# Two-layer streaming encoder on eight cores: the first layer's pooling steps moved behind the last four score groups of a round

**Profile.** The page is one execution under the profiler, slowest core; times in us unless marked ns, Lnnn a source line. Parts: engine busy times, 40 slices in busy tenths (PEclk is TensorE's granted clock), DMA queues, the critical chain, the costliest instruction groups (busy, mean ns, idle before and its releaser), DMA issues.

```text
span 1645.4 us, 32286 instructions; the slowest of 8 cores (1622.8 to 1645.4 us)
## 1 busy us (share of the span) xinstructions
PE 1470.9 (89%) x10167; PEld 778.2 (47%) x10167; DVE 940.2 (57%) x2165; ACT 829.5 (50%) x1403; POOL 292.5 (18%) x551
## 2 busy tenths in 40 slices
PE   5788898989898998777899999999999999999983
PEld 2333444444344444333455655555555555555531
DVE  2645555555455554554666666666666666666652
ACT  3445565556555555443454555555545555444521
POOL 2312313131313132120011111111111111101000
PEclk9899999999999999787999999999999999999996
DMA  9737474747374638875234424333334333222232
GB/s 200 116 75 143 109 163 88 162 96 169 78 184 94 148 89 156 267 206 144 72 86 95 97 81 107 89 93 97 88 100 102 79 97 88 82 62 65 60 84 73
DMA packets 206807, 184.42 MB, mean 112 GB/s; under 512 B 160877, under 2 KB 172421, under 8 KB 205874
## 3 DMA queue, kind: packets, MB, share of 16 engines
q1 hardware_dynamic: 186498, 147.55, 34.9%
q0 software_dynamic: 20144, 34.81, 12.4%
HBM read 128.82 MB, written 50.79 MB: 109 GB/s over the span
## 4 chain that ended last, share of the span: by engine, by line
PE 70%; DMA 9%; DVE 9%; issue 5%; ACT 5%; POOL 0%; SPq 0%; DVEq 0%; ACTq 0%; POOLq 0%
PE pD L1563 25%; PE pD L726 11%; PE pD L1542 7%; PE pD L741 6%; PE pD L1573 6%; PE pD L734 4%; DMA mixedT<-att 4%; PE pN L1618 2%; PE pS L789 2%; DVE tA L1045 2%; DMA W<-w0in 2%; PE pS L1605 2%; PE pN L803 2%; DMA x1d<-xq 1%; DMA W<-h 1%
## 5 line engine op out<-in xcount | busy, mean ns | idle before, releaser
L1563 PE MATMUL pD<-W,hTa 128*128 128x512 bf16 (+1 forms) x1152 | 274.1, 389 | 0.5 <-DVE ysb L1091 0.5
L726 PE MATMUL pD<-W 128*128 128x512 bf16 x1024 | 247.1, 394 | 11.6 <-DVE W L1124 11.6
L1563 PE MATMUL pD<-W,hTb 128*128 128x512 bf16 x960 | 230.4, 390 | 0.0
L1180 DVE TENSOR_TENSOR ex<-ex,E 128x512 bf16<-128x512 bf16 (+2 forms) x156 | 74.9, 481 | 213.0 <-ACT ex L954 212.5
L954 ACT ACTIVATE ex<-pS 128x1024 bf16<-128x1024 f32 (+3 forms) x156 | 154.2, 989 | 67.2 <-PE pS L789 64.6
L1563 PEld LDWEIGHTS pD<-W,hTa 128*128 128x128 bf16 (+1 forms) x1152 | 112.9, 100 | 128.3 <-issue 14.1
L726 PEld LDWEIGHTS pD<-W 128*128 128x128 bf16 x1024 | 98.7, 101 | 138.1 <-issue 39.1
L741 PE MATMUL pD<-W,mixedT 128*128 128x512 bf16 x512 | 127.4, 401 | 21.0 <-DMA mixedT<-att 15.5
L1563 PEld LDWEIGHTS pD<-W,hTb 128*128 128x128 bf16 x960 | 94.5, 100 | 104.6 <-issue 9.4
L734 PE MATMUL pD<-W 128*128 128x512 bf16 x544 | 132.2, 390 | 10.1 <-DMA W<-h 6.3
L1573 PE MATMUL pD<-W,outT 128*128 128x512 bf16 (+1 forms) x528 | 131.0, 393 | 10.2 <-DMA outT<-outm 6.0
(11 more groups left out here) (200 smaller groups left out, 2246.5 us busy)
## 6 DMA issues: line engine op xcount, KB each, us to landing
xr<-xp SPq DMA_DIRECT2D x32, 512.0 KB, 5.6
xq<-xp SPq DMA_DIRECT2D x32, 512.0 KB, 5.8
x1d<-xq SPq DMA_DIRECT2D x32, 512.0 KB, 3.7
xr<-x1d SPq DMA_DIRECT2D x32, 512.0 KB, 4.3
xq<-x1d SPq DMA_DIRECT2D x32, 512.0 KB, 4.3
yp<-xq SPq DMA_DIRECT2D x32, 512.0 KB, 2.6
w1b<-w1in POOLq DMA_DIRECT2D x48, 256.0 KB, 5.3
W<-w1b POOLq DMA_DIRECT2D x6, 2048.0 KB, 15.4
```

Source lines behind the costliest of these rows:

```text
L726: i = e.matmul(out=out, lhsT=w[:, kc, c * 128:(c + 1) * 128], rhs=rhs[:, kc, :], start=kc == 0, stop=kc == 7)
L1180: e.tensor_tensor(out=x, in0=x, in1=t, op=ALU.mult).then_inc(*S["v_PT"].tick(s[1:]))
L1563: i = e.matmul(out=ring(s)[0:nt, :], lhsT=hT1(c)[:, kc, 0:nt], rhs=w[:, kc, :], start=kc == 0, stop=kc == 7)
```

**Starting point.**

| | us |
|---|---|
| median of three runs | 1644.33 |
| the runs | 1640.55, 1644.33, 1724.96 |
| time of the profiled execution | 1646.97 |
| span of its slowest core (4) | 1645.4 |
| spans of the other cores | 1622.8 to 1635.9 |
| mean granted TensorE clock, all cores | 0.943 to 0.950 |

**Reference program.**

```
u, q, k, v, gp, ga = split(rmsnorm(x) @ w_in)
# A) pooling: 4 channel groups g with windows w = 2, 4, 8, 16
pooled[t, g] = (u[t-w+1] + ... + u[t]) / min(t+1, w) - u[t]
mixed[t, g]  = (pooled[t, g] @ w_mix[g]) * scale
# B) attention: a frame sees its own 64-frame chunk and the 8 chunks before it
att = softmax(q k^T / 8 + bias) @ v
y = concat(mixed * silu(gp), att * silu(ga)) @ w_out
x1 = x + rmsnorm(y)
```

**Modification.** In rounds 0 to 5 (tiles m = 1 to 6) VectorE's four pooling steps leave the dense list and stand behind the last four score groups of the round, one behind each, after that group's `pv`; `hist` follows the fourth. GpSimd's window sums are started by a step of their own, `("sums", m)`, at the place where pool 0 stood. Round -1 (tile 0) and round 6 (tile 7) keep the old places, there too with `sums` as its own step. Nothing of what is computed changes. The dense list is two items shorter in rounds 0 to 5, so pieces of weights that are inserted by their count from its end stand up to two items earlier.

```diff
@@ round_items
-        nxt["u"].append(("call", ("pool", m, 0), ("pool", m, 1)))
+        nxt["u"].append(("call", ("sums", m)) if 0 <= r < NMT - 2 else ("call", ("sums", m), ("pool", m, 0), ("pool", m, 1)))
         if m == NMT - 1:
             nxt["u"].append(("pool_p", m, 0))
-        nxt["q"].append(("call", ("pool", m, 2)))
-        nxt["gp"].append(("call", ("pool", m, 3)) if m == NMT - 1 else ("call", ("pool", m, 3), ("hist", m)))
+        if r == -1 or r == NMT - 2:
+            nxt["q"].append(("call", ("pool", m, 2)))
+            nxt["gp"].append(("call", ("pool", m, 3)) if r >= 0 else ("call", ("pool", m, 3), ("hist", m)))
@@ plan, the loop over the groups of a round, after pv
             pending.append((r, hp, j))
+            if r + 1 < NMT - 1 and n >= len(groups) - 4:
+                step("pool", r + 1, n - len(groups) + 4)
+                if n + 1 == len(groups):
+                    step("hist", r + 1)
@@ pool0, GpSimd's steps
-                    elif s[0] == "pool" and s[2] == 0:
+                    elif s[0] == "sums":
                         sums(s[1], uT, 512)
```

**Outcome.** Run time went down by 1.6%.

The changed kernel takes 1617.79 us in the median of four runs (1615.83 to 1620.19), against 1644.26, the median of the kernel before with one execution more than in the table above: a ratio of 0.9839, 95% interval 0.9811 to 0.9866. That is 26.5 us less where 31.5 were forecast: a gain that is clear of the noise and under 2%.

What follows compares the result with a forecast made beforehand. VectorE's order, not its load, was taken to bound rounds 0 to 5 by making TensorE wait. 20.9 + 8.9 (clock) + 1.7 = 31.5 us off 1646.97 gives 1615.5, or 1612.8 against the median; range 1604 to 1624.

Steps and rivals of the forecast that it cites:

- The wait and its cause: Rounds 1 to 5: pool steps ahead of the norm on VectorE make `pv` wait, 20.9 us; round 0's multiplication wait, 1.7.
- rival B: Rounds 0 to 5: waits go, but other short waits keep the clock low; gain 22.6 us, 1621.7; chance 0.13.
- The price beside the sums: VectorE instructions with both inputs in SBUF take up to 1.51 us beside GpSimd's sums; this eats slack, not time.
- The clock: Behind the removed `pv` waits of rounds 1 to 5 the low clock goes too: 8.9 us on core 4.
- Rival C: A core with more clock to gain sets the time: core 5's estimate, gain 36.2 us, 1608.1; chance 0.24.
- The queues: DMA and queue edits, weight pieces up to two products earlier, count as 0; bound minus 8.7 to plus 8.7 us.
- A further gain has no place here: In the groups the pool steps move to, no TensorE wait is left, so nothing more is gained.
- the slack of 2 us: Multiplications of groups 16 and 17 in rounds 1 to 5 finish 2.2 and 2.1 us before TensorE needs them.
- The second layer: Its part of the span should not change by more than a few us, or the forecast is wrong.
- Rivals D and E: D: `pv` wait only shortened, 1622.8, chance 0.10. E: moved pool steps delay multiplications, slower, 1655.5 or 1652.8, chance 0.03.

Runs made afterwards that it cites:

- sumslater: Kernel before, with GpSimd's sums in rounds 0 to 5 started only after VectorE's pool 1: ratio 0.9915 to the kernel before, mean span 13.9 us less.
- places: Changed kernel with two empty items in the dense list, so weight pieces stand where they stood before the change: ratio 0.9862 to the kernel before.
- late residual loads: Changed kernel with SyncE's two residual loads moved from a round's end behind the next round's transposes of att and h: ratio 0.9834 to the kernel before.
- double: Changed kernel with every moved pool step done twice in rounds 0 to 5: ratio 0.9985 to the kernel before.
- wcmid: Changed kernel with a round's eight weight pieces placed between the first V products and the sums: ratio 0.9856 to the kernel before.
- the changed kernel again: The changed kernel unaltered, measured once more as base on the chip of other runs: ratio 0.9868 to the kernel before.

**Why the prediction was right, and where it missed.**

**The wait and its cause**: right. Five waits of 4.17 us and one of 1.70 went on every core, 22.6 us. After the change L1071 (L1066 before) ended 0.82 us ahead of TensorE in round 2, where 1.0 was forecast. The total alone would not tell this from rival B: 1617.8 lies 5.0 above the forecast and 3.9 under B's 1621.7. The waits and the granted clock do.

**The price beside the sums**: right, and shown by sumslater. In round 2 of the changed kernel one multiplication meets the sums (1.28 us against the 1.34 in the forecast), and it ate slack. The norm's gate multiplication, priced at 1.51, took 0.43: it started between two of GpSimd's instructions. So the rule of the Trainium skill (SBUF — State Buffer, "Who interferes with whom") agrees with the traces, of before (1.51 and 0.41 us) and of this run (1.28), and it didn't decide the time.

**The clock**: the low clock went with the waits. The granted clock between 273 and 290 us on core 4 was 0.90, and it is 1.00 in the same part of round 2 after the change (the number before DMA share and GB/s):

```profile
273.00:290.00 17.00, 12.82 (x79) 5.76 (x78) 9.88 (x12) 8.42 (x12) 10.11 (x9) 0.90 0.32 39
...
258.00:276.00 18.00, 18.00 (x125) 8.66 (x124) 8.88 (x13) 13.54 (x18) 10.82 (x13) 1.00 0.31 60
```

The size stands as far as it can be read. The price that I took from core 4, 8.9 us, is 11.1 in the mean over the cores by the same reading, and the part of the mean span's fall that waits don't explain is 10.5. Rival B is out. Rival C is out too: core 5, whose clock loss was 13.6 us as estimated, fell by 21.5 us in its span, not 36. Core 4 fell by 28.7 and was the slowest in two of the four executions, core 5 and core 3 in one each.

**The queues**: this is the step that failed. I wrote that the edits there count as 0 and that "no wait of TensorE hangs on them", with minus 8.7 to plus 8.7 us as bounds. What I had priced was the pieces' new places, which indeed cost nothing (places). What I had not priced was that the piece behind the sums keeps its time after them while the round's end comes some 5.5 to 7 us sooner (the wait of 4.17 and its low clock): it now goes out with the loads xr and xq, these take longer (7.7 and 9.3 us instead of 5.2 and 6.8), and the first consumers behind them wait. In the mean over the cores it came to 4.9 us more for the transpose of att and 1.1 for mix, and 1.2 for the exponentials; on core 4, the slowest of the profiled execution, mostly as mix (3.7 to 11.9). Against the 33.7 us that the same sum would give for the mean core (22.6 + 11.1), 27.0 came: 6.7 were given back, within the bound of 8.7, and 6.1 of them are the waits that grew, less those that shrank. The late residual loads, which take 1 MB out of that burst, win back 7.4 us here (standard error 2.3) and 1.2 (1.3) without the change.

**"A further gain has no place here", and the slack of 2 us**: the slack is right for the multiplications and not the tightest limit, as double shows. The first holds for these groups as far as it goes, but the late residual loads found a further gain at the round's border.

**The second layer**: from its first gate product on (758.05 to 731.3 us on core 4) the span is 2.0 us shorter, within the few that were allowed. Rivals D and E did not come.

**What to carry to other kernels.**

When a stall is taken out of a loop that is otherwise bound by one engine, ask what went on during the stall. Here another engine got ahead in it and sent its DMA out early; without the stall that DMA meets the round's other loads, they land later, and the first consumer behind them becomes the next wait. Price such a gain as the stall less what the next wait then lacks; here a fifth of it went that way. A step that waits for nothing still belongs behind the short step that another engine waits for, and of two ways to stand behind it neither was better.

**What the runs showed of the hardware beyond that.**

VectorE can pass beside the sums at its full speed: in the lines of round 2 after the change L1076 took 0.43 us from 269.24 on, between the end of one of GpSimd's instructions (268.09 + 1.06 = 269.15) and the start of the next (269.30), and the multiplication right behind it 1.28. So the price beside the sums is not the same for each instruction. The issue time of a load told little of when it landed: the second xr load went out 9.5 and 9.1 us before the last `pv` and took 5.2 and 7.7 us. One edit that empties the queue at one place (wcmid: transposes 1.6 us, against 8.6 in the changed kernel again) filled it at another by about as much (mix 13.1 us against 4.7).
